# A hybrid encoder layer on eight cores: rotation tables built in the down products, and x read back in steps

### Which function is being tuned?

```python
def rope_half(x, pos):
    d = x.shape[-1]
    inv = 1.0 / (ROPE_THETA ** (jnp.arange(0, d, 2, dtype=jnp.float32) / d))
    ang = pos.astype(jnp.float32)[..., None] * inv
    cos = jnp.cos(ang)[:, :, None, :]
    sin = jnp.sin(ang)[:, :, None, :]
    ...
    return jnp.concatenate([x1 * cos - x2 * sin, x2 * cos + x1 * sin], axis=-1).astype(x.dtype)

def reference(...):
        h = rmsnorm(x, norm_ffn1[l]) * (1.0 + sc1) + sh1
        x = x + 0.5 * g1 * swiglu(h, ffn1_w1[l], ffn1_w3[l], ffn1_w2[l])

        h = rmsnorm(x, norm_mix[l]) * (1.0 + sc2) + sh2
        x = x + g2 * token_mixing(h, positions, w_in[l], b_merge[l], ...)
        ...

# the end of token_mixing: the merge, and the output projection
    merged = (jax.nn.sigmoid(merge_a + b_merge[0]) * p_a
              + jax.nn.sigmoid(merge_r + b_merge[1]) * p_r)
    return merged @ w_out
```

### What was edited?

The angle steps take the first 6 of the 16 down units (up to three or four instructions in a unit) in place of the first 14. ScalarE's sines and cosines move from the start of the mixer to the down unit 6. GpSimd's four products follow them there; the third waits until group 0's normalised blocks are out of the memory that it writes, and the fourth until group 1's are (the last down unit). The 16 reads of x keep their size and order but are asked for one at a time, two at the end of each of the blocks `d` 1 to 4 of each merge half.

```diff
@@ act_ffn
                         act_modulate(act, 'm', i // NCH, i % NCH)
                         act_square(act, 'm', 2 + half, d)
+                        if i == 6:
+                            act_tables(act)
@@ dve_tables
-        if i == 1:
+        if i == 0:
             after('ang')
             step(dve.tensor_scalar(out=RTI, in0=RTC, scalar1=1.0 / TWO_PI, ...), 'ki')
             after('ki')
             step(dve.tensor_copy(out=RTM, in_=RTI), 'kf')
-        if i == 2:
+        if i == 1:
             after('kf')
             ...
-        if i == 3:
+        if i == 1:
             after('r1')
             ...
-        for base, dst, shift, w in ((4, RTS, 0.0, 's'), (9, RTC, math.pi / 2, 'c')):
+        for base, dst, shift, w in ((2, RTS, 0.0, 's'), (4, RTC, math.pi / 2, 'c')):
             if i == base:
                 ...
-            if i == base + 1:
+            if i == base:
                 ...
-            if i == base + 2:
+            if i == base + 1:
                 ...
-            if i == base + 3:
+            if i == base + 1:
                 ...
-            if i == base + 4:
+            if i == base + 1:
                 ...
@@ pool_tables_end
+        pool.wait_ge(NMU.sem, NMU.at(('m', 0, NCH - 1)))
+        pool.wait_ge(SPL[0].sem, SPL[0].at('out'))
         pool.tensor_tensor(out=TAC.rearrange("p n q h d -> p n (q h) d"), ...
         pool.wait_ge(ROP.sem, ROP.at('sn0'))
+        pool.wait_ge(NMU.sem, NMU.at(('m', 1, NCH - 1)))
+        pool.wait_ge(SPL[1].sem, SPL[1].at('out'))
         pool.tensor_tensor(out=TAS.rearrange("p n q h d -> p n q (h d)"), ...
@@ sp_back
-        for g in range(4):
-            if g == 0:
-                sp.wait_ge(TZ.sem, TZ.at(('y', 15)))
-                sp.wait_ge(MMC.sem, MMC.at((0, 1, 0)))
-            if g == 2:
-
-                sp.wait_ge(WOM.sem, WOM.at((0, NCH - 1, WORDER[0][1])))
-            sp.wait_ge(SPL[g].sem, SPL[g].at('out'))
-            for c in range(0, NCH, 2):
+        sp.wait_ge(TZ.sem, TZ.at(('y', 15)))
+        for hf in range(2):
+            for k in range(8):
+                g, c = 2 * hf + k // 4, k % 4 * 2
+                if hf and k == 0:
+
+                    sp.wait_ge(WOM.sem, WOM.at((0, NCH - 1, WORDER[0][1])))
+
+                sp.wait_ge(MMC.sem, MMC.at((hf, k // 2 + 1, MORDER[hf][1])))
+                sp.wait_ge(SPL[g].sem, SPL[g].at('out'))
                 sp.dma_start(out=X2[:, g, c:c + 2], in_=x1_d[...]...)
@@ act_mixer
         act_rs(act, 'm', 2)
         act_rs(act, 'm', 3)
-        act_tables(act)
```

### What did one profiled run look like?

One profiled execution on the slowest core, in us unless ns is written; L12 is line 12 of the kernel. 1 busy time (PEld: TensorE's weight loads), 2 busy tenths in 40 slices (PEclk: granted clock), 3 DMA queues, 4 the chain that ended last, 5 costly groups with the idle time before them and its releaser, 6 DMA issues.

```text
span 1748.5 us, 28582 instructions; the slowest of 8 cores (1738.7 to 1748.5 us)
## 1 busy us (share of the span) xinstructions
PE 1604.5 (92%) x9917; PEld 806.9 (46%) x10072; DVE 765.8 (44%) x1460; ACT 637.3 (36%) x973; POOL 267.2 (15%) x350
## 2 busy tenths in 40 slices
PE   0399999999999798999999889998999999999999
PEld 0244444444444354556555554443444444444444
DVE  2544434344446584655566785344532222222111
ACT  1432212222123666777766783213512221211100
POOL 0000101000101251101245452101100001000100
PEclk9999999999999998999999999999999999999999
DMA  9946758777929012000100226655264454744633
GB/s 256 239 111 145 164 143 174 167 149 148 189 62 161 17 25 37 2 2 2 26 2 9 35 34 130 112 103 114 37 109 72 73 91 92 143 73 76 111 70 94
DMA packets 60970, 166.20 MB, mean 95 GB/s; under 512 B 6560, under 2 KB 10784, under 8 KB 60832
## 3 DMA queue, kind: packets, MB, share of 16 engines
q0 software_dynamic: 34416, 92.32, 33.8%
q1 hardware_dynamic: 24240, 67.85, 12.3%
q10 hardware_dynamic: 2176, 4.19, 0.9%
HBM read 239.87 MB, written 16.78 MB: 147 GB/s over the span
## 4 chain that ended last, share of the span: by engine, by line
PE 81%; DMA 6%; issue 5%; DVE 4%; ACT 2%; POOL 1%; ACTq 1%; DVEq 0%; POOLq 0%; SPq 0%
PE pp L535 16%; PE pp L563 16%; PE pp L539 16%; PE pp L843 8%; PE pp L1080 6%; PE pp L1550 5%; PE pp L1051 4%; PE pp L1595 3%; DMA arena<-xT 2%; DMA arena<-w_ada 2%; PE pp L1573 1%; PE pp L1564 1%; PE pp L335 1%; PE pp L932 1%; DVE arena L466 1%
## 5 line engine op out<-in xcount | busy, mean ns | idle before, releaser
L535 PE MATMUL pp<-arena 128*128 128x512 bf16 x1379 | 335.7, 383 | 11.3 <-DVE arena L632 4.8
L539 PE MATMUL pp<-arena 128*128 128x512 bf16 x1379 | 333.0, 382 | 1.9 <-issue 0.4
L563 PE MATMUL pp<-arena 128*128 128x512 bf16 x1379 | 303.3, 379 | 1.5
L632 DVE TENSOR_TENSOR arena<-arena,pp 128x512 bf16<-128x512 f32 x176 | 120.9, 688 | 404.9 <-PE pp L539 384.8
L590 ACT ACTIVATE arena<-pp 128x512 f32<-128x512 f32 x176 | 105.0, 597 | 477.9 <-PE pp L535 464.3
L1061 ACT ACTIVATE arena<-pp 128x1024 bf16<-128x1024 f32 x256 | 250.5, 1022 | 70.7 <-PE pp L1051 69.3
L535 PEld LDWEIGHTS pp<-arena 128*128 128x128 bf16 x1408 | 138.4, 99 | 180.2 <-issue 19.1
L539 PEld LDWEIGHTS pp<-arena 128*128 128x128 bf16 x1408 | 138.7, 99 | 168.8 <-issue 5.2
L563 PEld LDWEIGHTS pp<-arena 128*128 128x128 bf16 x1408 | 137.8, 98 | 167.5 <-issue 2.9
L843 PE MATMUL pp<-arena 128*128 128x512 bf16 (+1 forms) x849 | 173.7, 352 | 18.2 <-ACT arena L861 7.9
L1080 PE MATMUL pp<-arena 128*128 128x129 bf16 x2048 | 160.8, 221 | 9.2 <-DVE arena L1101 9.2
(11 more groups left out here) (141 smaller groups left out, 1274.0 us busy)
## 6 DMA issues: line engine op xcount, KB each, us to landing
arena<-w_ada SPq DMA_DIRECT2D x72, 512.0 KB, 8.2
arena<-f1w POOLq DMA_DIRECT2D x44, 512.0 KB, 9.2
arena<-f2w POOLq DMA_DIRECT2D x44, 512.0 KB, 8.4
x_kept<-arena SPq DMA_DIRECT2D x32, 256.0 KB, 7.8
arena<-x_kept SPq DMA_DIRECT2D x16, 512.0 KB, 14.7
outT<-arena SPq DMA_DIRECT2D x16, 512.0 KB, 6.8
arena<-f1w POOLq DMA_DIRECT2D x16, 384.0 KB, 13.2
arena<-f2w POOLq DMA_DIRECT2D x16, 384.0 KB, 12.5
```

The costliest lines, as they stand in the source:

```text
L535: mm = pe.matmul(ps(2 * q), lhsT=W1s[n][j % 3][:, k, fl * 128:(fl + 1) * 128], rhs=HTG[n][half][:, k, :], start=(k == 0), stop=(k == NCH - 1))
L539: mm = pe.matmul(ps(2 * q + 1), lhsT=W3s[n][j % 3][:, k, fl * 128:(fl + 1) * 128], rhs=HTG[n][half][:, k, :], start=(k == 0), stop=(k == N ...
L563: mm = pe.matmul(ps(4 + half), lhsT=W2s[n][j % 2][:, f, dl * 128:(dl + 1) * 128], rhs=GT[n][:, f, half * 512:(half + 1) * 512], start=(f = ...
L632: dve.tensor_tensor(out=GT[n][:, f, half * 512:(half + 1) * 512], in0=SL[n][q], in1=ps(2 * q + 1), op=ALU.mult).then_inc(GLU.sem, GLU.up(( ...
```

### How fast was the old version?

| what | value |
|---|---|
| time, median of 3 | 1745.28 us (1743.85 to 1950.75) |
| profiled execution, its own time | 1750.26 us |
| its span on core 0, the slowest | 1748.5 us (cores 1738.7 to 1748.5) |
| PE busy | 1604.5 us, 92% |
| DVE busy | 765.8 us, 44% |
| ACT busy | 637.3 us, 36% |
| POOL busy | 267.2 us, 15% |
| mean granted TensorE clock | 0.989 on core 0, 0.991 to 0.994 on the others |
| first FFN's last 16 down units | about 494 to 572 us |
| merge with its `w_out` products | about 1051 to 1290 us |

### What did the forecast say?

TensorE, 92% busy, was taken to bound the kernel. 1745.3 - 5.6 (tables) - 7.5 (reads) = 1732.2 us, stated as 1733, as the slowest core may gain less; range 1728 to 1741.

### What happened to the run time?

The kernel now needs 0.8% less time.

The change took the kernel from 1747.35 us to 1733.09 us (medians of 6 executions each; three of the six of before are those of the table further up, three were measured beside the new ones). The ratio is 0.992 with a 95% interval of 0.9906 to 0.9935, so 11 to 16 us less. Executions in which the cores of a die show a lower clock than the others (two of the six of before) are left out of the ratios, though not of the medians. The profiled execution of after has cores of 1726.1 to 1737.2 us, median 1730.8, where before had 1738.7 to 1748.5, median 1744.1.

What follows compares the result with a forecast made beforehand.

Steps and rivals of the forecast that it cites:

- 0.8 back: Whole kernel: the sum 1732.2 us was stated as 1733, as the slowest core may gain less.
- The reads: Merge's second half: spreading the reads of x removes TensorE's 6.8 us wait for w_br; net gain 7.5 us.
- The 8.7 us: Merge's second half: stall and slower matmuls in the block of 19.1 us against the usual 10.4.
- The allowance of 1.2 us for short waits: Merge's second half: 1.2 us allowed for short waits with 1 MB of reads beside each of four blocks.
- the burst's 9.3 us: Merge's second half: delay of w_br behind eight reads of x, landing after 14.8 us against 5.5 alone.
- 3.5 as the upper bound: Merge's second half: 1 MB of reads delays weights by up to 3.5 us, the last landing at 10.7 of 10.4.
- The tables: Mixer's rg tiles: moving sines and GpSimd products removes TensorE's 7.9 us wait for ScalarE's PSUM releases; net gain 5.6 us.
- the 13.32 us: Mixer's start: VectorE's five normalising products, about 2.7 us each against 0.7 undisturbed, each ending behind a GpSimd table product.
- The down units: Units last 4.75 us; VectorE's fullest sums to about 5 and may be some 4 late before TensorE notices.
- The fourth product: Last down unit: GpSimd's 4.26 us product holds VectorE's last addition of squares, giving back 2.3 us at TensorE's sum.

Runs made afterwards that it cites:

- tables' part alone: Kernel after with the reads of x put back in their two bursts, run twice; the second gave 1742.05 us against 1747.84, ratio 0.9967.
- reads' part alone: Kernel before with the reads of x spread over the merge, tables as before: 1742.74 us against 1748.61, ratio 0.9961.

### Why was the prediction right, and where its steps missed?

The kernel was forecast at 1733 us and measured at 1733.09, and the main causes are the two that were named: TensorE no longer waits 6.8 us for weights delayed by the reads of x, and no longer 7.9 us for ScalarE to free PSUM banks at the mixer's start. That the two numbers agree to 0.1 us is luck. The forecast started from 1745.3 us for the kernel before, which has a median of 1747.35 with the executions measured since, took 13.1 us off it and added 0.8 back; the measured gain is 11 to 16 us. Some steps were off, and their errors are small or cancelled.

**The reads: right in cause and size.** The forecast was that eight reads of 512 KB in a row delay one load of merge weights, and that spreading them saves 7.5 us net. With this part alone the kernel took 0.9961 of the time (0.9947 to 0.9976), 6.8 us less, and the second half of the merge (half 1) with its `w_out` products went from 120.5 to 113.2 us in the whole change. The block behind the burst took 16.9 to 19.8 us on the eight cores and takes 10.4 now. That it was the burst was shown by moving it: with the eight reads asked for together three blocks later, the long block (17 to 23 us) came three blocks later, and the second half took 94.9 us in place of 85.4. The 8.7 us that the forecast took for the stall (a block of 19.1 us in place of 10.4) held 6.8 of waiting and 1.9 of slower matmuls: the granted clock in the wait and for 6 us behind it was 0.73 and 0.74, then 1.00. The allowance of 1.2 us for short waits was about enough: four of eight cores lose 0.7 to 1.2 us in one block, and the two stages together gained 7.3 us where 7.5 were forecast. These are the rows of the kernel before, core 0, that show the clock (length, busy times, then granted clock, DMA share and GB/s):

```profile
1186.00:1193.00 7.00, 0.46 (x2) 0.21 (x3) 3.20 (x5) 0.63 (x1) 2.12 (x4) 0.73 1.07 193
1193.00:1199.00 6.00, 6.00 (x22) 2.38 (x21) 0.13 (x1) 1.36 (x3) 0.00 (x0) 0.74 0.45 78
1199.00:1205.50 6.50, 6.45 (x30) 2.94 (x30) 5.21 (x8) 3.47 (x7) 0.15 (x1) 1.00 0.00 0
```

The step that was scaled worst is the delay of a weight load by 1 MB of reads, taken as a quarter of the burst's 9.3 us, so 2.3, with 3.5 as the upper bound (the landing at 10.7 us written for that bound should be 10.6; nothing hung on it). Measured it was 2 to 5 us for 1 MB, and 5 to 8.6 for 2 MB where the reads went in two groups of four. That is more than in proportion to the burst's 8 to 10 for 4 MB. The likely reason is that this burst had been asked for 6 to 11 us ahead of the weights and was partly done: with 4 MB asked for at the same moment as the weights, the delay was 9 to 14.6 us. The Trainium skill, "DMA: Bandwidth & Descriptors", section "Queues, rings and completion order", says that each DMA engine goes round the queue rows that have work, a packet at a time. The landings here agree: the reads of x are on another queue than the weights, and with all eight asked for at the same moment the load's last piece landed at 1222.9 us on the slowest core, 5.5 us ahead of the last of the reads. So the load shares with the reads and does not wait them out.

**The tables: the wait went as forecast, and the two causes named for it don't simply add.** The prediction put the 7.9 us down to the sines that ScalarE takes first and then to GpSimd's products, which hold VectorE's normalising products, and gave the net gain as 5.6 us. Alone this part brought a ratio of 0.9967 (0.9952 to 0.9982), 5.8 us; by the stage lengths of the whole change it was 6.5 less and 1.5 more, 5.0. With GpSimd's products put back to the mixer's start and only the sines left early, TensorE's wait was 4.6 us in place of 7.9, and the stage of the rg, qk and v tiles was already 3.9 us shorter. ScalarE has a table load and three sines less there, 3.3 us together, ahead of the modulated blocks that TensorE waits for; one table load of 1.28 us comes back behind the first of them, ahead of the first Silu. Moving the products as well brought 2.6 us more there and cost 1.5 in the down units, 1.1 net. So in this order the sines bring most of the net gain.

That doesn't make them the cause of most of the wait. In the kernel before, core 0, these were ScalarE's first three releases (L861, the Silu that frees a bank) and TensorE's tiles between them (L843):

```profile
575.76 10.52 PE L843 MATMUL pp<-arena 128*128 128x512 bf16 x47
582.21 0.58 ACT L861 ACTIVATE arena<-pp 128x512 bf16<-128x512 f32 x1
586.80 0.58 ACT L861 ACTIVATE arena<-pp 128x512 bf16<-128x512 f32 x1
587.52 1.89 PE L843 MATMUL pp<-arena 128*128 128x512 bf16 x8 [1.24 <-ACT arena L861]
595.24 0.58 ACT L861 ACTIVATE arena<-pp 128x512 bf16<-128x512 f32 x1
```

And two releases after the change, where that line is L868, core 6:

```profile
584.42 0.60 ACT L868 ACTIVATE arena<-pp 128x512 bf16<-128x512 f32 x1
586.32 0.58 ACT L868 ACTIVATE arena<-pp 128x512 bf16<-128x512 f32 x1
```

Where nothing holds VectorE, as after the change, a release follows the other every 1.9 us. The first one of before ended at 582.8 us even with the sines ahead of it. An estimate from these rows puts the second at 584.7 and the third at 586.6, and TensorE, which takes a tile every 1.73 us, would have needed them at 586.3 and 588.0; the margin stays above 0.5 us to the last of these tiles. So by this estimate TensorE would not have waited without GpSimd's products in the way, with the sines where they were. That kernel wasn't built, so this half of the account is argued and not shown. By the run and the estimate together, the products alone cost 4.6 us, the sines alone nothing, and both together 7.9. The prediction was right to name both, and it did not say that either costs less alone than the two together.

The prediction also left out the slower matmuls behind this wait. On core 0 of before the granted clock was 0.54 from 596 to 599 us; the waits of the stage fell by 5.8 us and its length by 6.5. That the clock makes the difference is likely and was not tested.

That the holding itself is real is shown by the timelines: VectorE's product of 0.68 us, begun beside a GpSimd product, ended 0.55 us behind the end of that one, four times in a row, in the kernel before and again with the products put back. Only four of the five in the 13.32 us were held, though; the prediction spread the time over all five as 2.7 us each. The Trainium skill, "SBUF — State Buffer", section "Terms", says that VectorE and GpSimd arbitrate for one pair of ports, which is held for the full instruction while the loser blocks. The traces agree, with the 0.55 us above.

**The down units: the step failed, and not by the slack.** The prediction said that VectorE may be some 4 us late there before TensorE notices, that each of its products waits for one of GpSimd's, and that its fullest unit sums to about 5 us, against the 4.75 us that a unit lasts; so TensorE would not wait. The slack was sized well: VectorE's residual addition was 5.0 us late and TensorE waited 1.3 us for it, so it could have been 3.7 us late at no cost. What failed is how late VectorE is: one product waited behind three of GpSimd's in a row, 7.63 us in place of 0.68, so that the fullest unit took VectorE 9.8 us. The addition due at 542.1 us came at 547.1 (times of core 6; the wait is the same on every core). The fourth product was sized nearly right: 2.3 us were to be given back at the sums of squares, and the waits there rose from 1.6 to 3.7, by 2.1.

**Attention: 3 us that weren't forecast, and that don't follow the change.** Its median fell from 389.8 to 386.8 us. In six more profiles it was 387.9 and 388.4 (tables' part alone, twice), 388.8 (reads' part alone), 387.2 (GpSimd's products put back), 388.7 (all eight reads three blocks later) and 390.4 (two groups of four reads), which follows neither part. With one profile of each, a small share of the 3 us could still be the change's. It does follow how long a core waits there for `w_qk`, the second load of projection weights, and how its clock falls then:

| core | attention, us | wait for `w_qk`, us | clock in its first 50 us |
|---|---|---|---|
| before, core 0 | 391.9 | 2.5 | 0.90 |
| before, core 3 | 388.6 | 0 | 0.93 |
| after, core 0 | 386.6 | 0 | 0.97 |
| after, core 2 | 390.3 | 2.6 | 0.93 |
| after, core 6 | 393.1 | 3.2 | 0.90 |

After the change the slowest core (6) had the longest such wait, which is why the slowest cores differ by 11.3 us in the two profiles and the medians by 13.3. Why one core's load lands late and another's not wasn't tried; it stays open. Every core asks for that load within some 5 us of the others.

### What carries over to other kernels?

A background transfer is not free because its own reader can wait: ask what other load has a deadline beside it. Here a weight load had 3 to 4 us of slack, 1 MB beside it cost its block 0 to 1.2 us (2.3 once in another profile), 2 MB twice cost as much as 4 MB once, and the 6.8 us wait cost another 1.9 in slower matmuls.

When preparatory work is moved to an engine's idle time, price the engines that it shares something with: of 7.9 us removed, 2.1 came back at the sums and 1.3 in a down unit. And try the pieces one by one: moving the sines alone, 3.3 us of ScalarE's work, had already brought 3.9 us and cost nothing elsewhere, and GpSimd's products added 1.1 net. What a piece brings depends on what was moved before it, so such a share is not yet the share of the cause.

### What the hardware did that was not expected

Whether VectorE gets in between two GpSimd instructions can differ. With the four products at the mixer's start, one VectorE product finished behind each of them, and they took 1.99, 2.44, 4.26 and 4.26 us. In the down units three ran one behind the other in 2.09, 2.08 and 3.88 us, and VectorE's product, begun 0.7 us into the first, got in behind none of them until the last was done. Both patterns are the same on all eight cores of every profile with the products in that place (three profiles and five). What decides it is open.
